# Running the first projection after a LayerNorm by token tile

## The edit

The first unit of the dense layer and of layer 1 goes through a new function that streams one tile of 128 columns at a time: both blocks of tile 0, then both of tile 1. Between the two blocks of tile 0 stand the transposes of tile 1, and in the dense layer its residual. VectorE takes the low parts of tile 0 inside the norm of tile 1, ahead of its wait for the inverse root. In layer 1 the filler goes from 24 + 8 to 18 matmuls. The target of each product is the same bank as before, in quarters rather than halves.

```diff
@@ -1013,7 +1013,7 @@
                 at = (slice(None), slice(2 * pair, 2 * pair + 2))
                 nc.vector.tensor_tensor(a_lo[at], y32[at], a_hi[at].bitcast(F32), ALU.subtract).then_inc(y_lo, 1)
 
-            def layer_norm(n, ready, source):
+            def layer_norm(n, ready, source, between=None):
 
                 dve.wait_ge(ln_loaded, 32 * (n + 1))
                 for t in range(TT):
@@ -1028,6 +1028,8 @@
                         ins = nc.vector.scalar_tensor_tensor(xs[:, t, half], source(t, h), mean_var[:, t, 0:1], ln_gb[:, 0, half],
                                                              ALU.subtract, ALU.mult)
                     step(ins)
+                    if t and between:
+                        between()
                     dve.wait_ge(ln_rstd, TT * n + t + 1)
                     for h in range(2):
                         half = slice(512 * h, 512 * h + 512)
@@ -1152,7 +1154,7 @@
                     nc.vector.tensor_scalar(trig[:, 1, :], trig[:, 1, :], -1.0, 0.5 * np.pi, ALU.mult, ALU.add).then_inc(angles_ready, 1)
                     lo_of_unit(1)
                 else:
-                    lo_of_x(2, (0, 2, 1, 3))
+                    lo_of_x(2, (2, 3))
                     lo_of_unit(2)
 
                 for i in range(NZ):
@@ -1246,12 +1248,12 @@
                     else:
                         dve.wait_ge(w_used, WO_UNIT[l] + NWO)
 
-                layer_norm(2 * l, mixers_ready, lambda t, h: bank[4 + 2 * t + h][:])
+                layer_norm(2 * l, mixers_ready, lambda t, h: bank[4 + 2 * t + h][:], None if l else lambda: lo_of_x(1, (0, 1)))
                 if l:
                     dve.wait_ge(xt_psum, 16)
                     nc.vector.tensor_copy(x32_part(3), tiles(bank[3][:], 4)).then_inc(x32_last, 1)
                 if l == 0:
-                    lo_of_x(1, (0, 2, 1, 3))
+                    lo_of_x(1, (2, 3))
                     lo_of_unit(2)
                     for j in range(1, FP + 1):
                         b = 2 * ((j - 1) % 2)
@@ -1276,7 +1278,7 @@
                         else:
                             dve.wait_ge(w_used, Z_UNIT[1])
 
-                    layer_norm(1, dense_ready, lambda t, h: bank[4 + 2 * t + h][:])
+                    layer_norm(1, dense_ready, lambda t, h: bank[4 + 2 * t + h][:], lambda: lo_of_x(2, (0, 1)))
             assert units[0] == MOE_UNIT, (units, MOE_UNIT)
 
             def hot(column):
@@ -1536,6 +1538,24 @@
                                            k == 0, k == KT - 1)
                 last.then_inc(w_used, 1)
 
+            def first_by_tile(n, to):
+
+                m_hi, m_lo = next_unit(KT)
+                for t in range(TT):
+                    tokens = slice(t * P, (t + 1) * P)
+                    for f in range(2):
+                        if t == 0 and f:
+                            transpose_x(n, 1)
+                            if n == 1:
+                                residual(1, (1,))
+                        channels = slice(f * P, (f + 1) * P)
+                        for k in range(KT):
+                            if f == 0 and k % (KT // 2) == 0:
+                                pe.wait_ge(xt_lo, 4 * n + 2 * t + 1 + (k > 0))
+                            last = product(to[:, 256 * f + t * P:256 * f + (t + 1) * P], (m_hi[:, k, channels], m_lo[:, k, channels]),
+                                           (a_hi[:, k, tokens], a_lo[:, k, tokens]), k == 0, k == KT - 1)
+                last.then_inc(w_used, 1)
+
             def scores(l, q):
 
                 width = P * (q + 1)
@@ -1663,13 +1683,16 @@
             keep_busy(14, 7)
             pe.wait_ge(first_loaded, 16)
             for l in range(DEPTH):
-                for t in range(TT):
+                for t in range(TT - l):
                     if l == 0:
                         pe.wait_ge(x_loaded[t], 16)
                     transpose_x(2 * l, t)
-                    keep_busy(((3, 12), (24, 8))[l][t], (3, 7)[t])
+                    keep_busy(((3, 12), (18,))[l][t], (3, 7)[t])
                 for i in range(NZ):
-                    project(l, i)
+                    if l and i == 0:
+                        first_by_tile(2, bank[Z_BANKS[0]])
+                    else:
+                        project(l, i)
                     if l == 0 and i == 1:
 
                         pe.wait_ge(rows_loaded, 16 * 7)
@@ -1728,13 +1751,16 @@
                 for t in range(TT):
                     mix_plain(l, 3, t)
                 for t in range(TT):
-                    transpose_x(2 * l + 1, t)
                     if l == 0:
-                        residual(1, (t,))
+                        if t == 0:
+                            transpose_x(1, 0)
+                            residual(1, (0,))
                     else:
+                        transpose_x(3, t)
                         route(t)
                 if l == 0:
-                    for kind, j in DENSE_ORDER[:-2]:
+                    first_by_tile(1, bank[0])
+                    for kind, j in DENSE_ORDER[1:-2]:
                         if kind == "d":
                             pe.wait_ge(h_lo_ready, j + 1)
                             down(2 * (j % 2), h_hi_t, h_lo_t)
```

## The program it belongs to

```python
for l in range(2):
    y = hybrid_mixer(x, w_in[l], w_o[l], ...)       # z = x @ w_in[l], then four mixers, then @ w_o[l]
    x = layer_norm(ALPHA * x + y, ln1_g[l], ln1_b[l])
    if l == 0: f = (silu(x @ wg) * (x @ wu)) @ wd    # dense, hidden width 2816
    else:      f = moe_swiglu(x, ...)                # 8 experts, top 2
    x = layer_norm(ALPHA * x + f, ln2_g[l], ln2_b[l])
```

## Where the time went without the edit

| | |
|---|---|
| median of 3 runs | 1399.45 us |
| the profiled execution's own time, and its span | 1399.51 us, 1397.7 us |
| TensorE busy | 1367.1 us (98%), 7138 matmuls |
| VectorE, ScalarE busy | 1158.7 us (83%), 944.8 us (68%) |
| chain of waits, by engine | PE 88%, DVE 6%, POOL 2% |
| granted TensorE clock over the span | 0.992 |

### Profiler output for the unedited kernel

The page is one execution under the profiler, slowest core; times in us unless marked ns, Lnnn a source line. Parts: engine busy times, 40 slices in busy tenths (PEclk is TensorE's granted clock), DMA queues, the critical chain, the costliest instruction groups (busy, mean ns, idle before and its releaser), DMA issues.

```text
span 1397.7 us, 20520 instructions
## 1 busy us (share of the span) xinstructions
PE 1367.1 (98%) x7138; PEld 1148.6 (82%) x7138; DVE 1158.7 (83%) x1163; ACT 944.8 (68%) x973; POOL 200.3 (14%) x146
## 2 busy tenths in 40 slices
PE   9999999999997999999999999999999999999996
PEld 8867999989856888888888888888888888888884
DVE  6986444467967799899898989998999988999997
ACT  5433333444526688888888888888888888888883
POOL 3000000000017412013012112201201120120100
PEclk9999999999999999999999999999999999999998
DMA  9806655556249799999999999999999999999991
GB/s 310 304 31 222 200 181 181 185 168 196 84 168 345 284 384 384 381 388 366 399 374 379 383 372 391 373 388 391 369 391 371 377 379 387 389 372 368 385 403 68
DMA packets 153201, 435.76 MB, mean 312 GB/s; under 512 B 7530, under 2 KB 48886, under 8 KB 153153
## 3 DMA queue, kind: packets, MB, share of 16 engines
q1 hardware_dynamic: 148560, 421.38, 81.7%
q0 software_dynamic: 3152, 9.34, 1.8%
q10 hardware_dynamic: 1440, 4.40, 1.0%
HBM read 426.65 MB, written 8.43 MB: 311 GB/s over the span
## 4 chain that ended last, share of the span: by engine, by line
PE 88%; DVE 6%; POOL 2%; SPq 1%; DMA 1%; issue 1%; ACT 1%; DVEq 0%
PE pair L1474 27%; PE pair L1476 27%; PE pair L1475 27%; PE pair L1635 2%; POOL work L644 2%; PE pair L1821 2%; DMA raw<-in_w_in_dram 1%; DVE w_lo L977 1%; DVE work L1052 1%; DVE w_lo L989 1%; SPq L512 1%; PE pair L1582 1%; PE pair L1481 0%; PE pair L1869 0%; PE pair L1497 0%
## 5 line engine op out<-in xcount | busy, mean ns | idle before, releaser
L989 DVE TENSOR_TENSOR w_lo<-raw,w_hi 128x1024 fp32r<-128x1024 f32 x630 | 785.0, 1288 | 47.3 <-ACT w_hi L730 23.0
L730 ACT ACTIVATE w_hi<-raw 128x1024 fp32r<-128x1024 f32 x672 | 709.0, 1062 | 168.9 <-PE pair L1476 165.1
L1474 PE MATMUL pair<-w_hi,a_hi 128*128 128x512 f32 (+1 forms) x944 | 368.4, 390 | 0.1
L1476 PE MATMUL pair<-w_hi,a_lo 128*128 128x512 f32 (+1 forms) x944 | 365.2, 387 | 0.0
L1475 PE MATMUL pair<-w_lo,a_hi 128*128 128x512 f32 (+1 forms) x944 | 364.9, 387 | 0.0
L623 POOL TENSOR_TENSOR w_lo<-raw,w_hi 128x1024 fp32r<-128x1024 f32 x42 | 119.8, 2852 | 646.8 <-ACT w_hi L730 646.8
L1474 PE MATMUL pair<-w_hi,h_hi 128*128 128x512 f32 x536 | 209.5, 391 | 0.3 <-DVE h_lo L1384 0.3
L1475 PE MATMUL pair<-w_lo,h_hi 128*128 128x512 f32 x536 | 208.7, 389 | 0.0
L1476 PE MATMUL pair<-w_hi,h_lo 128*128 128x512 f32 x536 | 208.6, 389 | 0.0
L1476 PEld LDWEIGHTS pair<-w_hi,a_lo 128*128 128x128 f32 x944 | 177.9, 188 | 36.1
L1474 PEld LDWEIGHTS pair<-w_hi,a_hi 128*128 128x128 f32 x944 | 178.0, 189 | 35.1 <-issue 0.5
(11 more groups left out here) (232 smaller groups left out, 901.6 us busy)
## 6 DMA issues: line engine op xcount, KB each, us to landing
raw<-in_moe_wg_dram SPq DMA_DIRECT2D x112, 1024.0 KB, 7.3
raw<-in_moe_wu_dram SPq DMA_DIRECT2D x112, 1024.0 KB, 7.2
raw<-in_moe_wd_dram SPq DMA_DIRECT2D x112, 1024.0 KB, 7.5
raw<-in_w_in_dram SPq DMA_DIRECT2D x17, 1024.0 KB, 5.5
raw<-in_ffn_wg_dram SPq DMA_DIRECT2D x11, 1024.0 KB, 5.3
raw<-in_ffn_wu_dram SPq DMA_DIRECT2D x11, 1024.0 KB, 5.4
raw<-in_ffn_wd_dram SPq DMA_DIRECT2D x11, 1024.0 KB, 5.1
raw<-in_w_o_dram SPq DMA_DIRECT2D x8, 1024.0 KB, 9.0
```

The lines of the kernel that those rows point to most:

```text
L730: nc.scalar.activation(w_hi[:, split_slot(n), half], raw[:, n % RAW_SLOTS, half], ACT.Copy).then_inc(w_hi_ready, 1)
L989: nc.vector.tensor_tensor(w_lo[:, slot, half], raw[:, n % RAW_SLOTS, half], w_hi[:, slot, half].bitcast(F32), ALU.subtract).then_inc(w_lo_ ...
L1474: nc.tensor.matmul(target, s_hi, m_hi, start=first, stop=False)
L1476: return nc.tensor.matmul(target, s_lo, m_hi, start=False, stop=last)
```

## Timing with the edit

The edit cost 0.66% of the run time.

The changed kernel takes 1408.32 us (median of 5 runs, 1407.46 to 1412.07) against 1399.45 us: ratio 1.0066, 95% interval 1.0053 to 1.0078, so 8.9 us slower. The profiled execution took 1407.46 us with a span of 1405.6 us, 7.9 us over the one before.

A forecast was written before the change was run, and what follows sets the result against it. TensorE was taken to bound the kernel at both places. Losses of 4.5 us in the dense layer and 3.6 us in layer 1 sum to 8.1 us on about 1399 us, giving 1407.5 us, range 1402.5 to 1412.

The forecast's parts named there:

- TensorE has no spare time here: From the dense layer's first product on, TensorE has no gap to speak of; the chain of waits lies on it for 88%.
- the doubled matmuls: In both first units, 96 matmuls of 128 columns for 48 of 256, each with its own weight load: 10.7 us per unit.
- the early start: First tile's products start once its low parts are ready: about 116.5 us in the dense layer, 309.5 us in layer 1.
- half the columns do not take half the time: Both first units: a 4-byte 128x128 load has a floor of 0.111 us per matmul, read from the router's 8-column matmuls.
- the second tile's transposes and its residual: Dense layer, now between the products: about 1.1 us for the transposes and 1.7 us for the residual.
- Dense layer: First unit there: 116.5 + 10.7 + 1.1 + 1.7 = 130.0 us; reader near 129.9 instead of 125.35, 4.5 us later.
- Layer 1: First unit there: 309.5 + 10.7 + 1.0 + 0.2 = 321.4 us against 317.79, 3.6 us later despite 14 fewer filler matmuls.
- The sum of the two forecasts: Dense layer and layer 1 together: 4.5 us and 3.6 us later make 8.1 us.
- all of it reaches the end: What TensorE gains or loses at the two places should reach the kernel's end nearly one for one.
- if the loads hide behind the streams: Both units: 128 columns take about 0.067 us, layer 1 gains 0.5, dense loses about as much; 1399 us; within 0.3%: chance 0.11.
- if the stream runs at a quarter rate: Both units: 128 columns take about 0.22 us, some 29 us in all, 1429 us; no separate chance, slower overall 0.85.

## Review

### Why the prediction was right

The forecast was 1407.5 us, in a range of 1402.5 to 1412; 1408.32 were measured. Its argument was that TensorE has no spare time here, that the doubled matmuls cost some 5 us in each of the two units, and that the early start wins little of it back. "Reader" stands for ScalarE's first instruction on the sums of such a first unit, so its start tells when the unit is done.

**The main cause.** The change doubles the matmuls of two units (48 of 256 columns become 96 of 128 in each), and a matmul that takes a new 4-byte 128x128 stationary operand costs 0.111 us even when it streams half as much; 256 columns cost 0.12. In the kernel before with nothing changed but this split, at the old place and with the old waits, the time was 1409.53 us against 1399.66: 9.9 us, and 2 x (96 x 0.1117 - 48 x 0.12) is 9.9. With the early start kept and 48 matmuls of 256 columns (the tokens of a tile stationary, the weights streamed, and the step that brings the result back to the old layout left out) it took 1399.44 us against 1399.49. The change, 1408.32 us, is the first of these less the 1 to 1.5 us that the overlap wins.

**The step that carried the forecast held: half the columns do not take half the time.** It was read from the matmuls of the router, which picks the experts: they stream 8 columns and still start 0.111 us apart. The changed kernel shows 0.1117 us at 128 columns. The kernel before with its two units in quarters of 64 columns shows 0.111 us at the full clock, in the 2.1 us before the clock fell, in a single run. A half-rate stream for narrow operands, which would give about the same (0.107 us) at 128 columns, would have given about 0.056 at 64. A fixed price of every matmul is excluded as well, since 2-byte matmuls of one column, each with its own 128x128 load, follow at 0.027 us in the kernel before. That the load of the stationary operand is what takes the 0.111 us fits all this but is not isolated, as no matmul here goes without one.

The Trainium skill has the load's cost in "TensorE: Matmul & The Clock Gate", section "LDWEIGHTS (loading the stationary operand)": columns / 1.2 ns, so about 107 ns for 128 as an estimate from that formula, and independent of the contraction size. The 0.111 us measured lie 4% above it. The Trainium skill gives in the section "Back-to-back issue gap" of the same page about 81 ns for a matmul of 128 columns in a stream of loads and matmuls; for these 4-byte operands the traces say 111, and they decide.

**The early start came as forecast.** TensorE began at 116.66 us in the dense layer (forecast 116.5), 2.35 us earlier than before.

**What eats it was named.** The forecast said that the second tile's transposes and its residual would stand between the products. In the dense layer they take 2.2 us, and the first matmul behind them another 0.46 us until the next one starts. Before, they stood ahead of the products; the work is moved, not saved. In layer 1 the transposes do the same, and with the tokens stationary also a wait of 0.97 us for the second tile's low part, which the 96 narrow matmuls of the change hide. That is why even the early start without the doubled count was worth only 0.2 us at the readers.

**The terms.** Dense layer: 4.5 us forecast, 4.8 measured at the reader of the first unit, of which 0.1 was there before the unit. Two small misses cancel in it, by luck: the transposes took 0.9 us rather than 1.1, and the 0.2 us from the last product to the reader were added for layer 1 but not here. Layer 1: 3.6 forecast, 3.6 to 3.7 measured (its reader is 8.49 us late, less the 4.82 or 4.87 brought along from the dense layer). The sum of the two forecasts, 8.1, came out as 8.5 at that reader (326 us) and still 8.5 at 414 us, ahead of the experts. That all of it reaches the end held but for 0.6 us: the last copies of the expert stage are 7.9 us late, because behind a stretch of 8.4 us without matmuls the granted clock came back three matmuls sooner than in the profile before. The code of that stage is the same in both kernels. The forecast of 1407.5 us stands 0.8 us below the median.

**The ways to another outcome.** Two other prices had been considered for a matmul of 128 columns: 0.067 us, if the loads hide behind the streams (1399 us), and 0.22 us, if the stream runs at a quarter rate (1429 us). The 0.1117 us refute both. That the reordering itself costs was a rival after the result. With the new order on VectorE and matmuls of 256 columns the readers lose 1.1 to 1.2 us in each unit, 2.3 us in all, since the second tile then comes that much later and nothing is gained for it. The median of that kernel was 1403.36 us; its runs were 1401.0 to 1406.7 us, the slower ones at a lower mean granted clock whose place no trace shows. The split in the old order loses the whole 9.9 us without it.

### What to carry to other kernels

Before halving the moving side of a matmul to start earlier, look for a matmul with few columns in the same trace and the same stationary type: its distance to the next is the floor, and if the present stream is near it (0.12 against 0.111 us here), every split is paid nearly in full. If a stage has to begin on half the tokens, make that half the stationary operand and stream the weights: the count stays. But the result then lies token by channel, and bringing it back was not built or measured here; with the gain at 0.2 us even without that step, it would hardly have paid in this kernel. And ask what stood between the start and the end of the stage: transposes and residuals that move behind the first products take back what the early start gives.

### What the runs showed of the hardware

The granted clock can fall to its lower level, 1.2 GHz, in a stage of narrow matmuls, though TensorE is busy without a gap in it. With matmuls of 64 columns it was 0.50 from 122.5 us to 163.3 us, and the starts lay 0.213 us apart rather than 0.111; the 256-column products behind had begun at 159.03 us. The same came again in layer 1, from 351.2 to 392.1 us. At this level matmuls of 64, 128 and 256 columns all start 0.213 us apart.

With 128 columns it fell in layer 1, for 20 us, in the run that let TensorE stand idle for 1.17 us just ahead of the narrow unit, and not in the one without that gap (1420.58 against 1409.53 us). Nor did it fall in the profile of the changed kernel, whose gap ahead of that unit was 0.46 us, nor in the dense layer of any profiled run with 128 columns, once behind a gap of 1.33 us. So a gap alone does not bring it on, and which mixture does stays open. One of the four runs with the gap took 1411.13 us at a mean clock of 0.991 rather than 0.985, so even there it is not certain to fall.

Behind 8.4 us without matmuls, early in the expert stage, the clock was at the lower level (0.50) in the profiles before and after alike, and it came back three matmuls of 512 columns sooner in one than in the other. The stretch from there to the next transposes took 13.8 us before and 13.3 after, and 14.0 with the tokens stationary, by the same code. A difference of 0.6 us here is the clock's, and no part of the price of the matmuls.
